# A streaming-encoder layer on eight cores: the order of loads, write-backs and down-projection in the first two tiles

**Profiler page.** How to read it: one execution, slowest core, us unless ns; L and a number is a source line. 1 busy time by engine, 2 the same in 40 slices (tenths; PEclk the granted TensorE clock), 3 DMA queues, 4 the chain that set the end, 5 groups by cost and what they waited for, 6 DMA issues and landing times.

```text
span 2487.7 us, 39249 instructions; the slowest of 8 cores (2465.5 to 2487.7 us)
## 1 busy us (share of the span) xinstructions
PE 2238.2 (90%) x11008; PEld 1018.1 (41%) x11008; DVE 1666.7 (67%) x2140; ACT 1331.6 (54%) x2031; POOL 546.5 (22%) x889
## 2 busy tenths in 40 slices
PE   4788897887799999999999999999999999999796
PEld 2333443333344444444444444444444444444342
DVE  7646687566687787668766785567854668424785
ACT  3623653154452667437672667726688356786160
POOL 3011551114212141113201141011410114100141
PEclk9889998999899999999999999999999999999898
DMA  9884778749766345645367354573546735254542
GB/s 209 209 183 124 139 147 206 238 115 205 183 180 228 124 154 158 204 163 174 98 175 249 115 178 121 153 239 115 178 111 152 230 120 185 73 141 129 179 153 93
DMA packets 133467, 406.15 MB, mean 163 GB/s; under 512 B 15708, under 2 KB 23132, under 8 KB 133228
## 3 DMA queue, kind: packets, MB, share of 16 engines
q1 hardware_dynamic: 97424, 280.54, 37.1%
q0 software_dynamic: 32352, 116.08, 19.5%
q10 hardware_dynamic: 3488, 7.04, 1.0%
HBM read 369.45 MB, written 75.76 MB: 179 GB/s over the span
## 4 chain that ended last, share of the span: by engine, by line
PE 76%; DMA 11%; DVE 5%; issue 3%; ACT 3%; POOL 1%; DVEq 0%; SPq 0%; ACTq 0%; POOLq 0%
PE ps L634 21%; PE ps L370 20%; PE ps L650 10%; PE ps L540 9%; PE ps L561 9%; DMA sb_wslot<-wts 5%; PE ps L607 4%; DMA sb_wslot<-wtb 2%; DMA res<-sb_xr 1%; PE ps L382 1%; DMA wtb<-sb_wslot 1%; DVE sb_cc L1163 1%; DVE sb_cn L1089 1%; ACT sb_hTx L719 1%; DMA sb_kslot<-kvk 1%
## 5 line engine op out<-in xcount | busy, mean ns | idle before, releaser
L807 ACT ACTIVATE sb_pt<-ps 128x1024 bf16<-128x1024 f32 x576 | 574.0, 999 | 198.6 <-PE ps L540 187.9
L634 PE MATMUL ps<-sb_hTh,sb_wslot 128*128 128x512 bf16 x2816 | 627.8, 385 | 29.9 <-DMA sb_wslot<-wts 27.5
L650 PE MATMUL ps<-sb_wslot,sb_arena 128*128 128x512 bf16 x1408 | 494.7, 385 | 19.6 <-DMA sb_wslot<-wts 15.3
L370 PE MATMUL ps<-sb_hTx,sb_wslot 128*128 128x512 bf16 (+1 forms) x1664 | 404.0, 393 | 40.9 <-DMA sb_wslot<-wtb 20.2
L634 PEld LDWEIGHTS ps<-sb_hTh,sb_wslot 128*128 128x128 bf16 x2816 | 275.9, 99 | 372.1 <-issue 57.2
L1163 DVE SCALAR_TENSOR_TENSOR sb_cc<-ps,sb_consts,sb_cc 128x511 f32<-128x511 f32 x352 | 263.6, 749 | 130.6 <-ACT sb_cc L847 100.7
L540 PE MATMUL ps<-sb_qa,sb_kslot 96*128 96x512 bf16 x896 | 306.5, 387 | 22.2 <-ACT sb_pt L807 21.3
L847 ACT ACTIVATE sb_cc<-ps,sb_consts 128x512 f32<-128x512 f32 x352 | 273.6, 778 | 75.0 <-PE ps L634 62.9
L1089 DVE RECIPROCAL sb_cn<-ps 64x512 f32<-64x512 f32 x60 | 201.5, 3359 | 157.6 <-PE ps L561 156.8
L1362 POOL TENSOR_TENSOR sb_arena<-sb_cc 128x512 bf16<-128x512 f32 x176 | 224.2, 1274 | 365.0 <-ACT sb_cc L855 364.6
L561 PE MATMUL ps<-sb_pt,sb_kslot 128*128 128x512 bf16 x896 | 300.8, 382 | 0.0
(11 more groups left out here) (161 smaller groups left out, 2336.8 us busy)
## 6 DMA issues: line engine op xcount, KB each, us to landing
sb_wslot<-wtb SPq DMA_DIRECT2D x356, 512.0 KB, 4.2
sb_wslot<-wts POOLq DMA_DIRECT2D x76, 512.0 KB, 12.2
wtb<-sb_wslot SPq DMA_DIRECT2D x54, 512.0 KB, 10.1
sb_kslot<-kvv SPq DMA_DIRECT2D x96, 256.0 KB, 5.1
sb_kslot<-kvk SPq DMA_DIRECT2D x96, 192.0 KB, 4.3
out<-sb_htm POOLq DMA_DIRECT2D x32, 512.0 KB, 5.8
res<-sb_xr POOLq DMA_DIRECT2D x28, 512.0 KB, 5.0
sb_htm<-res POOLq DMA_DIRECT2D x28, 512.0 KB, 7.9
```

Of the source, the lines that this page charges most:

```text
L370: ins = pe.matmul(ps[b][0:lhsT(i).shape[1], 0:Tt], lhsT=lhsT(i), rhs=rhs(i), start=i == 0, stop=i == n - 1)
L634: ins = pe.matmul(ps[b][:, :], lhsT=wu[:, kc * 256 + br * 128:kc * 256 + (br + 1) * 128], rhs=hTh[:, kc * T:(kc + 1) * T], start=kc == 0, ...
L650: ins = pe.matmul(ps[b][:, :], lhsT=arena[:, kc * T + s * 128:kc * T + (s + 1) * 128], rhs=wd[kc // 4][:, (kc % 4) * 512:(kc % 4 + 1) * 51 ...
L807: act.activation(out=pt[k % NP][:, 0:W], in_=ps2[1 + k % 2][:, 0:W], func=AF.Exp, scale=ATTN_SCALE).then_inc(*S.up("act_exped", ("p", j, k)))
```

**Old kernel.**

- time, median of 3 runs: 2506.38 us
- the three runs: 2497.98, 2506.38, 2844.94 us
- profiled execution, span of its slowest core: 2487.7 us (cores 2465.5 to 2487.7); its time by the metric is not recorded apart
- TensorE busy: 2238.2 us, 90%
- VectorE busy: 1666.7 us, 67%
- ScalarE busy: 1331.6 us, 54%
- GpSimd busy: 546.5 us, 22%
- float32 load of a unit, 76 of them: 12.2 us from issue to landing, median
- write-back of a unit, 54 of them: 10.1 us from issue to landing, median
- bf16 load of a unit, 356 of them: 4.2 us from issue to landing, median

**Computes.**

```python
def layer(x, ...):                      # (8, 4096, 1024) float32, 16 meta tokens put in front
    h = layer_norm(concat([meta, x]))
    z = h @ w_in                        # pooling 512, q 384, kv 256, rope 32, two gates of 1024
    v_pool, c_q, c_kv, k_rope, g_logit = split(z)
    y_pool = multiscale_pool(v_pool, pool_w, pool_scale) @ p_pool     # windows 2, 4, 8, 16
    y_mla = mla_attention(c_q, c_kv, k_rope, ...) @ p_mla             # 8 heads, causal by chunks of 64
    g = sigmoid(g_logit + b_gate)
    t = (g[0] * y_pool + g[1] * y_mla) @ w_out
    h = layer_norm(ALPHA * h + t)
    c = causal_depthwise_conv3(h @ w_up)                              # 1024 -> 2 * 2816
    gate, up = split(c)
    f = (silu(gate) * up) @ w_down                                    # 2816 -> 1024
    return layer_norm(ALPHA * h + f)[:, 16:]
```

**Change tried.** Six of the 22 up units (6, 9, 12, 15, 18, 21) are written back in tile 0, and so read as bf16 from tile 1 on. In tile 0, the first half of the down-projection runs by chunks over four PSUM banks (6, 7, 0, 1) and the attention of tile 1 is woven into the second half alone. GpSimd issues loads at more and earlier places: in the merge of tile 0, around its norms, and during the first half of the down-projection, from a program that follows the order of the work (`first_down`). In tile 0 the cast of a block of tile 2's input is put 6 places after its norm step, not 22, and the steps stand elsewhere. ScalarE makes the reciprocals of the odd heads (Ln, then Exp of the negative) for tile 1 also, not for tile 0 alone.

```diff
--- before.py
+++ after.py
@@ -32,6 +32,7 @@
 U_UP = 24
 U_DN = 46
 NUNITS = 58
+WRITTEN_EARLY = {U_UP + jc for jc in (6, 9, 12, 15, 18, 21)}
 UNIT_COLS = {U_UR: 1536, U_UN: 1536, U_DN + 5: 1024, U_DN + 11: 1024}
 
 C_BG = 0
@@ -108,7 +109,7 @@
 
 def write_back_at(u):
 
-    return 1 if U_UP <= u < U_DN else 0
+    return 1 if U_UP <= u < U_DN and u not in WRITTEN_EARLY else 0
 
 
 def size(j):
@@ -130,6 +131,11 @@
     return out
 
 
+def by_scalar(j, h):
+
+    return j <= 1 and h % 2 == 1
+
+
 def attn_order(j):
 
     steps = attn_steps(j)
@@ -144,22 +150,26 @@
 
 
     dense = [("up", jc, br, kc) for jc in range(NFC) for br in range(2) for kc in range(8)]
-    dense += [("down", half, kc, s) for half in range(2) for s in range(4) for kc in range(NFC)]
+    if i == 0:
+        dense += [("down", 0, kc, s) for kc in range(NFC - 2) for s in range(4)]
+        dense += [("down", 0, kc, s) for s in range(4) for kc in (NFC - 2, NFC - 1)]
+    dense += [("down", half, kc, s) for half in range(1 if i == 0 else 0, 2) for s in range(4) for kc in range(NFC)]
     more = i + 1 < NT
     attn = list(attn_order(i + 1)) if more else []
-    first, last = 356, len(dense) - 8
+    first, last = 442 if i == 0 else 356, len(dense) - 8
     weight = [1.0 if first <= n < last else 0.0 for n in range(len(dense))]
     total = sum(weight)
     marks = {}
     if more:
         marks[2 * 16] = [("front2",)]
         for g in range(4):
-            marks[360 + 28 * g] = [("window", g)]
+            marks[(456, 472, 490, 508)[g] if i == 0 else 360 + 28 * g] = [("window", g)]
     if i + 2 < NT:
         for s in range(4):
-            marks.setdefault(366 + 34 * s, []).append(("xstat", s))
-            marks.setdefault(374 + 34 * s, []).append(("xnorm", s))
-            marks.setdefault(396 + 34 * s, []).append(("xcast", s))
+            at = (356, 392, 446, 480)[s] if i == 0 else 366 + 34 * s
+            marks.setdefault(at, []).append(("xstat", s))
+            marks.setdefault(at + (14 if i == 0 else 8), []).append(("xnorm", s))
+            marks.setdefault(at + (20 if i == 0 else 30), []).append(("xcast", s))
     out, credit, a = [], 0.0, 0
     for n, tok in enumerate(dense):
         out += marks.get(n, [])
@@ -613,9 +623,9 @@
 
             def period(i):
                 down_bank, wd = {}, {}
-                banks.start(0, 8, 2 if i == 0 and NT > 1 else 0)
+                banks.start(0, 8, 4 if i == 0 and NT > 1 else 0)
                 for tok in ORDER[i]:
-                    if tok == ("down", 0, 0, 0):
+                    if tok == ("down", 1 if i == 0 else 0, 0, 0):
                         banks.start(6, 8, 6)
                     if tok[0] == "up":
                         jc, br, kc = tok[1:]
@@ -640,7 +650,11 @@
                                 done_with((i, "w", U_UP + jc), ("up", i, jc, 1))
                     elif tok[0] == "down":
                         half, kc, s = tok[1:]
-                        if kc == 0:
+                        if kc == 0 and i == 0 and half == 0:
+                            down_bank[s] = (6, 7, 0, 1)[s]
+                            for k in banks.swap(down_bank[s], ("res2", i, s, half)):
+                                pe.wait_ge(*S.at(k))
+                        elif kc == 0:
                             down_bank[s] = bank(("res2", i, s, half))
                         if s == 0 and kc % 4 == 0:
                             wd[kc // 4] = unit((i, "w", U_DN + 6 * half + kc // 4))
@@ -868,6 +882,8 @@
                         front2(i + 1)
                     elif tok[0] == "score" and tok[2] == 0:
                         exps(i + 1, tok[1])
+                    elif tok[0] == "value" and by_scalar(i + 1, STEPS[i + 1][tok[1]][0]) and STEPS[i + 1][tok[1]][3] and tok[2] == 2:
+                        head_inverse(i + 1, STEPS[i + 1][tok[1]][0], tok[1])
                     elif tok[0] == "xstat":
                         if tok[1] == 0:
                             load_rope(i + 2)
@@ -878,21 +894,23 @@
                 act.activation(out=hnorm(j, "in", s)[0:R, :], in_=xbuf(j, s)[0:R, :], func=AF.Copy).then_inc(
                     *S.up("act_hb", ("hb", "in", j, s)))
 
-            def head_inverse(h, k):
-
-                act.wait_ge(*S.at(("pv", 0, k)))
+            def head_inverse(j, h, k):
+
+                act.wait_ge(*S.at(("pv", j, k)))
                 if h >= 2:
-                    act.wait_ge(*S.at(("onorm", 0, h - 2)))
-                act.activation(out=rec_odd, in_=ps[h % 2][64:128, 0:T], func=AF.Ln).then_inc(*S.up("act_inverse", ("lnsum", h)))
-                act.wait_ge(*S.at(("lnsum", h)))
-                act.activation(out=rec_odd, in_=rec_odd, func=AF.Exp, scale=-1.0).then_inc(*S.up("act_inverse", ("rec", 0, h)))
+                    act.wait_ge(*S.at(("onorm", j, h - 2)))
+                elif j > 0:
+                    act.wait_ge(*S.at(("onorm", j - 1, 7)))
+                act.activation(out=rec_odd, in_=ps[h % 2][64:128, 0:T], func=AF.Ln).then_inc(*S.up("act_inverse", ("lnsum", j, h)))
+                act.wait_ge(*S.at(("lnsum", j, h)))
+                act.activation(out=rec_odd, in_=rec_odd, func=AF.Exp, scale=-1.0).then_inc(*S.up("act_inverse", ("rec", j, h)))
 
             def attention(j):
                 for tok in attn_order(j):
                     if tok[0] == "score" and tok[2] == 0:
                         exps(j, tok[1])
                     elif tok[0] == "value" and STEPS[j][tok[1]][3] and tok[2] == 2 and STEPS[j][tok[1]][0] % 2 == 1:
-                        head_inverse(STEPS[j][tok[1]][0], tok[1])
+                        head_inverse(j, STEPS[j][tok[1]][0], tok[1])
 
             for s in range(3):
                 act.dma_start(out=htm[s][:, :], in_=x_d[s * 128:(s + 1) * 128, :]).then_inc(*S.dma(f"x_in{s}", ("xin", 0, s)))
@@ -1084,7 +1102,7 @@
                     dve.wait_ge(*S.at(("onorm", -1, 1)))
                 else:
                     dve.wait_ge(*S.at(("onorm", j - 1, 7)))
-                by_act = j == 0 and h % 2 == 1
+                by_act = by_scalar(j, h)
                 if not by_act:
                     dve.reciprocal(out=rec[0:64, 0:Tt], in_=o[64:128, 0:Tt]).then_inc(*S.up("dve_attn", ("rec", j, h)))
                 dve.wait_ge(*S.at(("rec", j, h)))
@@ -1362,6 +1380,20 @@
                 pool.tensor_tensor(out=arena[:, jc * T:(jc + 1) * T], in0=cv[d][:, 0:T], in1=cv[4 + d][:, 0:T], op=ALU.mult).then_inc(
                     *S.up("pool_glu", ("glu", i, jc)))
 
+            def first_down(i):
+
+                for tok in ORDER[i]:
+                    if tok[0] == "down" and tok[3] == 3 and (tok[2] % 4 == 3 or tok[2] == NFC - 1):
+                        loads_up_to((0, "w", U_DN + 6 * tok[1] + tok[2] // 4))
+                    elif tok[0] == "xstat":
+                        inverse_deviation(i + 2, "in", tok[1])
+                    elif tok[0] == "xcast":
+                        store_residual(i + 2, tok[1])
+                        if tok[1] in (1, 2):
+                            load_x(i + 2, tok[1] + 1)
+                        elif tok[1] == 3 and i + 3 < NT:
+                            load_x(i + 3, 0)
+
             def store_keys(j):
                 pool.wait_ge(*S.at(("kn", j, 7)))
                 pool.wait_ge(*S.at(("krope", j, 3)))
@@ -1400,12 +1432,16 @@
                 inverse_deviation(1, "in", 3)
                 loads_up_to((0, "w", U_G + 4))
                 store_residual(1, 3)
+            loads_up_to((0, "w", U_G + 7))
             if NT > 2:
                 load_x(2, 0)
                 load_x(2, 1)
             loads_up_to((0, "w", U_WO + 1))
             mixer_norm(-1)
+            loads_up_to((0, "w", U_WO + 3))
             mixer_norm(0)
+            if NT > 1:
+                loads_up_to((1, "w", U_INA + 1))
             for i in range(NT):
                 if i + 1 < NT:
                     load_query_mask(i + 1)
@@ -1424,15 +1460,15 @@
                 product(i, NFC - 1)
                 if i + 1 < NT:
                     halo_sums(i + 1, 0, NFC)
+                if i == 0 and NT > 2:
+                    first_down(i)
                 for s in range(4):
-                    if i + 2 < NT:
+                    if i + 2 < NT and i > 0:
                         input_norm(i + 2, s)
                         if s in (1, 2):
                             load_x(i + 2, s + 1)
                         elif s == 3 and i + 3 < NT:
                             load_x(i + 3, 0)
-                    if i == 0 and s == 1:
-                        loads_up_to((0, "w", U_DN + 5))
                 for s in range(4):
                     output_norm(i, s)
                     if s == 0 and i + 3 < NT:
```

**Forecast.** The prediction took TensorE to bound the kernel, waiting for weights in the first two tiles. Its terms, 10 + 15 + 8 + 20 = 53 us, less 2, gave 2455 us, range 2430 to 2486 us.

**After the run.** The edit saved 1.1% of the run time.

| | before | changed |
|---|---|---|
| median | 2503.95 us | 2473.76 us |
| lowest run | 2497.98 us | 2469.77 us |
| ratio, 95% interval | 1 | 0.9891, 0.9856 to 0.9927 |
| profiled execution | span 2487.7 us | time 2469.77 us, span 2468.2 us |

By the ratio about 27 us, 1.1%, were gained (30 by the medians), where 51 were forecast. Measured again beside the experiments, the same two kernels stood at 0.9929 (0.9901 to 0.9958), a gain of 18 us. The busy times of all engines hardly moved (TensorE 2238.2 to 2236.3 us); what went is waiting.

What follows compares the result with a forecast made beforehand.

Steps and rivals of the forecast that it cites:

- Earlier loads in the merge save the 10 us in front of the first up unit: Tile 0's first up unit: issuing its load at the last output-projection unit removes nearly all of 10.16 us of DMA, 10 us.
- The order by chunks lets the second half's units arrive in time: Tile 0's down-projection: a slot comes free every 16 matmuls, saving 15 us, plus 8 us of the following bf16 load.
- Tile 1 saves 20 us from six lighter units: Tile 1's up-projection: six of 22 units lose the float32 read and the write, saving 20 of 27.5 us.
- The six writes and the pressed attention cost tile 0 4 us, given back by the clock: Tile 0: six added writes and attention in the second half only cost 4 us, which the clock returns.
- Pressing the attention into the second half costs little, the shared reciprocals are off the path: Tile 0's down-projection, second half: ScalarE and VectorE keep up, helped by off-path reciprocals; within the 4 us allowed.
- The strongest way to the other side: Saturated stretch of tile 0: six write-backs hold slots, each stalling TensorE in full, 73 us against some 50 gained, 2530 us.
- the largest pair of terms: Tile 0's down-projection: 15 us from slots freed by chunks and 8 us from the bf16 load behind late write-backs.

**Why the forecast had the sign and the time in its range, but twice the gain.**

The change gained about 27 us of 2504 (ratio 0.9891, interval 0.9856 to 0.9927), and 18 when both kernels were measured again (0.9929, 0.9901 to 0.9958); 51 us and a time of 2455 us were forecast, and 2473.76 us was measured. The main cause of the gain is that weights reach TensorE sooner in the first two tiles. The start of tile 2's up-projection came 21.7 us earlier, and with one part put back at a time it came later by 11.5 us for the loads issued earlier in the merge, by 8.5 us for the order by chunks with the places of attention and loads that belong to it, and by 6.9 us for the six up units that tile 1 reads as bf16. The main cause of its being about half of the forecast is that TensorE's wait for float32 units in the down-projection of tile 0 stayed: 11.9 to 18.3 us over the cores before, 14.6 to 19.1 after. The write-backs of the down units kept it there: with them left out it was 0 to 4.8 us.

- *Earlier loads in the merge save the 10 us in front of the first up unit.* Right in mechanism and size: with those three groups of loads put back late, the up stage of tile 0 began 9.1 us later. The delay stayed, 11.5 us at the start of tile 2, and that kernel stood at 0.9963 of the time before, where the changed kernel beside it stood at 0.9929; the intervals of the two overlap. What the earlier issue used was DMA time that had been idle: from 200 to 225 us the DMA share was 0.21 with the loads late and 0.49 in the changed kernel.

- *The order by chunks lets the second half's units arrive in time, worth 15 us of the down-projection's wait and 8 us of the bf16 load behind it.* This is the step that failed. TensorE's wait there was 15.3 us before and 15.1 after on the slowest core, and the load behind it took 8.97 us of the chain before and 10.30 after. With the order by rows put back, its places of attention and loads too, the kernel was 8.5 us later at tile 2, so the order is worth about 8 us and not 23. The forecast counted a slot as free when its 16 matmuls were done. But each down unit is also written back in tile 0, and its slot is given on only when that write has landed. While the first half ran by chunks the DMA share was 1.03, and TensorE was busy 15.54 of 25 us. With the 5.5 MB of write-backs of the down units left out and the order of the loads kept, the wait on the profiled core was 0.3 us and not 15.1. Three things changed with them between 340 and 380 us of the slowest core: the median float32 load landed in 10.6 us and not 16.7, GpSimd waited for no write-back and not 9.3 us, and it waited 1.2 us for the store of a residual block and not 7.0 before it issued the last three loads. How the 15 us divide among these three is open. In the Trainium skill, "DMA: Bandwidth & Descriptors", section "Issuing engines are not separate DMA queues", it is said that DMAs of the scalar, sync and gpsimd engines run on the same 16 DMA engines and interleave. This run agrees with it, since GpSimd's loads landed sooner, 10.6 us and not 16.7, without SyncE's writes.

- *Tile 1 saves 20 us from six lighter units.* Right in mechanism, somewhat large: its up stage went from 117.9 to 102.8 us, 15 saved; with no unit written early it was 116.6 us.

- *The six writes and the pressed attention cost tile 0 4 us, given back by the clock.* Mis-sized, the second failure. With no early write-back tile 0's up stage took 98.6 us, with them 110.3: 12 us. The clock did not pay it back: in the stretch from 300 to 325 us, where TensorE had been full at 2.4 GHz (1.00), it was busy 19.59 of 25 us at a mean of 0.86, part of the stretch at the lower level of 1.2 GHz. The profile before had shown the danger, with a DMA share of 0.97 beside a full TensorE: there was little room for 3 MB more. The six write-backs put alone into the kernel before gave 1.0008 (0.9985 to 1.0031), nothing: tile 0 ended 12 us later and tile 1's up stage was 14 us shorter. In the changed kernel they are worth about 7 us by the marks. That the earlier loads and the order by chunks make part of the room that they take would explain this; it was not tested.

- *Pressing the attention into the second half costs little, the shared reciprocals are off the path.* Not isolated by any run. The first half ended 25.2 us earlier than before (357.7 and 382.9 us), and at the end of the second only 6.5 us of that were left, with the attention of both halves now in it; the down-projection as a whole took 90.2 us from the end of the up stage, 92.1 before. VectorE's reciprocals fell by four, 13.4 us of its busy time (201.5 to 188.1 us). They are not off the path altogether: from 385 to 425 us the chain of the changed kernel runs through TensorE's attention and, in three places, through ScalarE's logarithm for a reciprocal (L904) and the exponentials of the scores behind it. TensorE waited 1.0 us for ScalarE in that stretch, so that the price was small.

```profile
395.44 0.60 ACT sb_cn L904
...
396.78 1.03 ACT sb_pt L821
```

- *The strongest way to the other side, that the write-backs hold slots and cost 73 us, 2530 us.* It did not come. The direction was right, each of the six cost about 2 us of the stage, not the 12 us that one took on the chain. That other loads go on beside it is the likely reason.

The forecast summed 10, 15, 8 and 20 us, less 2. By the marks at tile 2 the parts were 11.5 for the loads, 8.5 for the order in place of 15 and 8, and 7 for the write-backs net of what they cost, 27 us, less an overlap: 21.7 in all by the marks, 27 by the timed ratio, 18 when measured again. That the time fell inside the wide range of 2430 to 2486 us owes something to that width, as the largest pair of terms, 23 us, was met by about 8. The overlap, and the few us between traces and timed runs, are not resolved further.

**What to carry to other kernels.**

Before counting a wait for a load as saved by a freer slot or an earlier issue, ask what else the slot and the issuing engine wait for, and look at the DMA share of the stretch. Here a slot also waited for its write-back, GpSimd stood up to 8.1 us behind a store, and at a share of 1.03 the loads took 16.7 us to land; a better order of the work left the wait at 15 us. Moving writes from one saturated stage into another was worth nothing by itself (1.0008 here); first make room. A share near 1 alone does not mean that TensorE waits: from 300 to 325 us of the kernel before it was 0.97 beside a full TensorE. It says that more work will not fit. To weigh a part of a change in such a stage, follow marks of each stage over all cores: a gain of 15 us and a loss of 11 in one stage look like 4 in the total.

**What was not expected of the hardware.**

Taking out 12 writes, 5.5 MB, in tile 0 cut a wait for float32 loads from 15.1 to 0.3 us on the slowest core. The median over the whole run hides why, 12.8 us from issue to landing with the writes and 11.8 without; in the stretch from 340 to 380 us it was 16.7 and 10.6. And where the six extra writes opened waits of a few us in a full stretch, the granted clock dipped too: from 300 to 325 us its mean was 1.00 on all eight cores before and also without early writes, 0.80 to 0.93 with the writes alone, and 0.86 to 1.00 in the changed kernel.
